# The gate weights' sixteen loads in the first stage of a retention and sliding-window decoder block: which turns issue them, and where in the turn

## Chip, cores and metric

One Trainium2 chip, eight NeuronCores, one launch. Each core handles half of one of the four sequences (4096 tokens, 32 chunks of 128) with all weights. The time is that of the slowest core, in microseconds.

## What is computed

The reference, cut to what matters here:

```python
h = rmsnorm(x, pre_mix_norm)
q_r, k_r, v_r, g_r, q_s, k_s, v_s, gate_r, gate_s = split(h @ w_in)
ret = silu(g_r) * group_norm(retention_chunkwise(q_r, k_r, v_r))
y_r = ret @ w_ret_out
y_s = swa_gqa_sinks(q_s, k_s, v_s, sinks) @ w_swa_out
merged = sigmoid(gate_r) * y_r + sigmoid(gate_s) * y_s
x = x + rmsnorm(merged @ w_out, post_mix_norm)
x = x + rmsnorm(relu(rmsnorm(x, pre_mlp_norm) @ w_up) ** 2 @ w_down, post_mlp_norm)
```

The last 2048 columns of w_in make gate_r and gate_s. They are needed only from the second stage on.

## The kernel before

Every engine's program is written out by hand, with semaphores, in five stages: a prefix (the retention state that the earlier half of the sequence leaves), the first stage (projections, retention, window attention, 32 turns c = 0 to 31, one chunk each), the second stage (gates, output projections, merge, in 16 groups of two chunks), the up and the down projections. The change lies in the first stage.

**TensorE, `pe_first`.** Turn c runs the scores of chunk c between projections of chunk c + 1: `ret_scores`, `win_scores`, `qr` (line 595), `win_scores`, `kr`, `outputs` (L706, L707), `qs`, `ksvs`, `v_lo`, `v_hi` (L601), then `win_out(c)` (L720), `kv(c)` (L730), and last `g_lo` and `g_hi` of chunk c + 1 (L601, sixteen 128x512 matmuls in a row: these sixteen close the turn). `win_out` waits for the transposed probabilities PTs. `kv` takes over the PSUM banks of the retention output, so its head h waits for VectorE's `ret` (L936) of that head.

**GpSimd, `pool_first`.** Turn c does, in this order: `sink_shift` (L1022, waits for the row maxima), two of the five sums of an MLP weight part on even turns or one on odd ones (L1041; parts run until turn 25), in turns 0 to 15 one load of the gate weights (L1061), `group_root` (L1028, L1030: the group norm's power -1/2, which VectorE's `gated` waits for before the four `ret` products), the remaining two sums or two copies (L1046), `pool_root` of chunk c + 3, `state_copy(c + 1)` (L1016). Turns 26 to 29 end with three more loads each (wro twice, wso once, L1076 and L1077).

The gate loads read 128 rows x 1024 float32 and write bfloat16; such a cast is issued from GpSimd's queue (q0 in the profile). Load number n fills k = n // 2, half n % 2 of tile wg (256 KB written). TensorE first reads wg in `pe_gate_r(0, 0)`, which takes the place of `qr` in turn 31 and waits for all sixteen loads.

**The DMA queue of SyncE, `sp_first`** (q1). Turn c issues `probs(c, 0)` and `probs(c, 1)` (L1146: the transposes of the two halves of P into PTs), `keys(c + 1)` (L1139: kdec), `sp_turn(c + 2)` (L1104: the transpose xT that the projections of chunk c + 2 read in turn c + 1), the load of the input rows of chunk c + 4 (L1083), on even turns the next MLP weight part (L1116), then the stores of ret, swa and xT, and on odd turns the store of the part.

Of the kernel before, what the change touches and what calls it, by code (L numbers as in the profile page):

```python
# [84 lines left out]
def build():  # L85
# [291 lines left out]
    def part_at(s):  # L377
        return 64 * (s // 2 + 1) if s < 16 else 512 + 16 * ((s - 16) // 2 + 1)
# [619 lines left out]
    def pool_root(pool, c):  # L998

        ss = fss[(c + 1) % 4]  # L1000
        pool.wait_ge(ac_ss, c + 2)
        if c >= 3:
            pool.wait_ge(ve_xs, c - 2)
        pool.tensor_scalar(out=ss[:, 1:2], in0=ss[:, 0:1], scalar1=EPS, scalar2=None, op0=ALU.add).then_inc(po_ms, 1)
        pool.wait_ge(po_ms, c + 2)
        pool.tensor_tensor(out=ss[:, 2:3], in0=ss[:, 1:2], in1=nhalf[:, 0:1], op=ALU.pow).then_inc(po_rs, 1)

    def pool_first(pool):
        def state_copy(c):
            if c == 0:  # L1010
                pool.wait_ge(ve_S0, 4)
            else:
                pool.wait_ge(ve_S, 4 * c)
            if c >= 2:
                pool.wait_ge(pe_o, 2 * (c - 1))
            pool.tensor_copy(out=Sbf[c % 2][:], in_=S[:]).then_inc(po_sb, 1)  # L1016

        def sink_shift(c):
            pool.wait_ge(ve_mx, 8 * c + 8)
            if c >= 2:  # L1020
                pool.wait_ge(ac_es, c - 1)
            pool.tensor_tensor(out=es[c % 2][:, 0:8], in0=nm[c % 2][:, 0:8], in1=nsink[:], op=ALU.subtract).then_inc(po_es, 1)  # L1022

        def group_root(c):
            pool.wait_ge(ac_gs, 4 * c + 4)
            if c >= 2:
                pool.wait_ge(ve_ret, 4 * (c - 1))
            pool.tensor_tensor(out=gss[c % 2][:, 4:8], in0=gss[c % 2][:, 0:4], in1=c_ge[:], op=ALU.add).then_inc(po_ga, 1)  # L1028
            pool.wait_ge(po_ga, c + 1)
            pool.tensor_tensor(out=gss[c % 2][:, 8:12], in0=gss[c % 2][:, 4:8], in1=nhalf[:], op=ALU.pow  # L1030
                               ).then_inc(po_gn, 1)

        def sums(s, lo, hi):

            if lo == 0:
                pool.wait_ge(ld_win[s % 2], part_at(s))
                if s >= 1:
                    pool.wait_ge(st_wp, 16 * s)
            t = win[s % 2]
            for p, a, b, op in UP_SUMS[lo:hi]:  # L1040
                pool.tensor_tensor(out=wout[:, p - 1, :], in0=t[:, a, :], in1=t[:, b, :], op=op).then_inc(po_wp, 1)  # L1041

        def copies(s):
            t = win[s % 2]
            for p, a in UP_COPIES:
                pool.tensor_copy(out=wout[:, p - 1, :], in_=t[:, a, :]).then_inc(po_wp, 1)  # L1046

        pool_root(pool, 1)

        pool.wait_ge(pe_pS, 1)  # L1050
        pool.wait_ge(ve_pn, 8 * NGX)
        state_copy(0)
        pool_root(pool, 2)
        for c in range(NT):
            s = c // 2
            sink_shift(c)
            if s < NSF:
                sums(s, 0, 2) if c % 2 == 0 else sums(s, 4, 5)
            if c < 16:
                k, hf = divmod(c, 2)  # L1060
                pool.dma_start(out=wg[:, k, hf * 1024:(hf + 1) * 1024],  # L1061
                               in_=w_in_d[k * 128:(k + 1) * 128, 3840 + hf * 1024:3840 + (hf + 1) * 1024]
                               ).then_inc(ld_wg, 16)
            group_root(c)
            if s < NSF:
                sums(s, 2, 4) if c % 2 == 0 else copies(s)
            if c + 3 < NT:
                pool_root(pool, c + 3)
            if c + 1 < NT:
                state_copy(c + 1)  # L1070
            w = c - 2 * NSF
            if 0 <= w < 4:
                if w == 0:
                    pool.wait_ge(st_wp, 16 * NSF)
                for k in (2 * w, 2 * w + 1):
                    pool.dma_start(out=wro[:, k, :], in_=w_ro_d[k * 128:(k + 1) * 128, :]).then_inc(ld_wrs, 16)  # L1076
                pool.dma_start(out=wso[:, w, :], in_=w_so_d[w * 128:(w + 1) * 128, :]).then_inc(ld_wrs, 16)  # L1077
# [995 lines left out]
    with nc.Block() as block:  # L2073
# [24 lines left out]
        @block.gpsimd  # L2098
        def _(pool):
            pool_prefix(pool)  # L2100
            pool_first(pool)
            pool_second(pool)
            pool_up(pool)
            pool_down(pool)
# [60 lines left out]
```

## Time and profile before

| | |
|---|---|
| time, median of 3 runs | 2001.54 us (1998.11 to 2006.95) |
| span of the profiled execution, slowest core (7) | 2001.2 us |
| spans of the eight cores | 1991.5 to 2001.2 us |
| TensorE matmuls busy | 1940.2 us, 97% of the span |
| TensorE granted clock, cores' means | 0.995 to 0.998 |
| VectorE, ScalarE, GpSimd busy | 59%, 42%, 39% |
| the core's 16 DMA engines busy in the first stage (167 to 701 us) | 89% |

No separate time of the profiled execution is given; its span stands for it, 0.3 us below the median. "Idle before, releaser" in the rows is the time in which an engine did nothing just before an instruction, and what ended it. The chain of waits follows the instructions that ended last back from the end of the program: a piece that appears in it was on the path. "DMA to landing" runs from a DMA's issue until its data is there.

### The profile page before, as it was taken

What the parts mean: (1) busy time and instruction counts of PE and PEld (TensorE: products, weight loads), DVE (VectorE), ACT (ScalarE), POOL (GpSimd) and SP (SyncE); (2) the same over time, 40 slices, a digit from 0 to 9 for tenths busy, and PEclk for the clock granted to TensorE, in tenths of its full rate; (3) what the DMA queues carried; (4) which work ended last, traced back from release to release, by engine and by line L of the source; (5) the groups of instructions that cost most, each with busy time, mean ns of one, the idle gap of its engine ahead of it and who ended that gap; (6) DMA issues with size and microseconds to landing.
All of it is one profiled execution on the core that took longest, in us unless ns stands there. A gap on an engine that the chain in (4) does not pass through costs nothing.

```text
span 2001.2 us, 49713 instructions; the slowest of 8 cores (1991.5 to 2001.2 us)
## 1 busy us (share of the span) xinstructions
PE 1940.2 (97%) x16428; PEld 1366.1 (68%) x16428; DVE 1182.2 (59%) x2283; ACT 838.6 (42%) x1820; POOL 786.3 (39%) x1008
## 2 busy tenths in 40 slices
PE   6998999999999999999999999999999999999997
PEld 3556667677777787787877878888888744444443
DVE  4875777777777634444443455666665555555553
ACT  4544555555555423233232336666666511111111
POOL 3403544444442245455522223666663222222221
PEclk9999999999999999999999999999999999999999
DMA  9959898988878996988446547566666874444441
GB/s 173 203 101 164 198 207 196 206 200 199 189 190 157 168 244 171 249 210 205 143 139 170 115 159 242 169 185 185 188 187 197 276 276 169 170 178 169 169 178 64
DMA packets 343578, 368.00 MB, mean 184 GB/s; under 512 B 214816, under 2 KB 269216, under 8 KB 338464
## 3 DMA queue, kind: packets, MB, share of 16 engines
q1 hardware_dynamic: 323712, 324.96, 59.2%
q0 software_dynamic: 15296, 22.55, 8.0%
q10 hardware_dynamic: 4320, 17.30, 2.6%
q8 instruction: 138, 2.26, 0.5%
q14 instruction: 112, 0.92, 0.2%
HBM read 210.87 MB, written 125.83 MB: 168 GB/s over the span
## 4 chain that ended last, share of the span: by engine, by line
PE 81%; DMA 6%; DVE 4%; issue 4%; ACT 3%; SPq 1%; POOL 0%; DVEq 0%; ACTq 0%; POOLq 0%
PE bank L1895 19%; PE bank L1556 12%; PE bank L1217 11%; PE bank L601 10%; PE bank L1210 8%; PE bank L595 7%; PE bank L1272 5%; DMA PTs<-P 2%; PE bank L403 2%; PE bank L413 2%; DMA xb<-xprev 1%; DMA u_s<-uo 1%; DVE uf L1715 1%; ACT P L824 1%; PE bank L720 1%
## 5 line engine op out<-in xcount | busy, mean ns | idle before, releaser
L1556 PE MATMUL bank<-hb,wu 128*128 128x256 bf16 x2560 | 303.7, 272 | 10.7 <-DVE hb L1680 4.6
L1895 PE MATMUL bank<-wv,uc 128*128 128x512 bf16 x1280 | 281.5, 379 | 0.3 <-issue 0.3
L1556 PEld LDWEIGHTS bank<-hb,wu 128*128 128x128 bf16 x2560 | 246.5, 98 | 49.1 <-issue 18.9
L601 PE MATMUL bank<-winA,xT 128*128 128x512 bf16 (+1 forms) x1288 | 247.7, 347 | 1.3 <-issue 1.3
L1217 PE MATMUL bank<-xTg,wg 128*128 128x256 bf16 x2048 | 235.3, 273 | 0.0
L1895 PEld LDWEIGHTS bank<-wv,uc 128*128 128x128 bf16 x1280 | 125.2, 98 | 151.5 <-issue 0.7
L1217 PEld LDWEIGHTS bank<-xTg,wg 128*128 128x128 bf16 x2048 | 200.6, 98 | 27.2
L595 PE MATMUL bank<-xT,winA 128*128 128x128 bf16 x3336 | 202.4, 219 | 1.7 <-DMA xT<-xs 1.7
L595 PEld LDWEIGHTS bank<-xT,winA 128*128 128x128 bf16 x3336 | 189.2, 98 | 9.1 <-issue 1.8
L601 PEld LDWEIGHTS bank<-winA,xT 128*128 128x128 bf16 x1288 | 114.0, 98 | 109.2 <-issue 3.0
L1419 POOL TENSOR_TENSOR mT<-t,t 128x512 bf16<-128x512 f32 x64 | 81.2, 1269 | 193.9 <-DVE t L1378 193.9
L1556 PE MATMUL bank<-hT,wu 128*128 128x256 bf16 x1024 | 132.7, 272 | 1.3 <-ACT ud L1618 1.0
L2037 POOL TENSOR_TENSOR dss<-dss 128x1 f32<-128x1 f32 x32 | 13.5, 423 | 292.6 <-ACT junk L1940 292.6
L824 ACT ACTIVATE P<-bank,nm 128x256 bf16<-128x256 f32 x256 | 105.5, 471 | 47.4 <-DVE nm L918 44.7
L1769 POOL TENSOR_TENSOR uo<-u 128x512 bf16<-128x512 f32 x64 | 68.5, 1070 | 142.8 <-ACT u L1622 142.8
L1210 PE MATMUL bank<-retTg,wro 128*128 128x256 bf16 x1024 | 122.2, 272 | 0.1
L1895 PE MATMUL bank<-wv,uT 128*128 128x512 bf16 x512 | 115.7, 379 | 0.0
L1272 PE MATMUL bank<-wo,mT 128*128 128x512 bf16 x512 | 113.3, 379 | 1.1 <-POOL mT L1419 1.1
L1707 DVE TENSOR_TENSOR ud<-ud,bank 128x512 f32<-128x512 f32 x64 | 44.0, 687 | 115.4 <-ACT ud L1618 95.1
L1375 DVE TENSOR_TENSOR t<-bank,sgr 128x512 f32<-128x512 f32 x64 | 44.2, 691 | 112.6 <-PE bank L1210 112.3
L918 DVE CUSTOM_DVE_ANT_0 bank<-bank,bias,nsink 128x256 f32<-128x256 f32 x256 | 108.7, 487 | 1.6 <-PE bank L691 1.5
L1556 PEld LDWEIGHTS bank<-hT,wu 128*128 128x128 bf16 x1024 | 99.3, 98 | 15.1 <-issue 3.8
(139 smaller groups left out, 3272.1 us busy)
## 6 DMA issues: line engine op xcount, KB each, us to landing
uT<-u_s SPq DMA_DIRECT2D x16, 2048.0 KB, 8.9
u_s<-uo SPq DMA_DIRECT2D x104, 256.0 KB, 3.4
xin<-x SPq DMA_DIRECT2D x32, 512.0 KB, 5.6
xres<-x SPq DMA_DIRECT2D x32, 512.0 KB, 5.6
out<-xres SPq DMA_DIRECT2D x32, 512.0 KB, 3.7
cx<-out SPq DMA_DIRECT2D x16, 1024.0 KB, 4.9
out<-cx SPq DMA_DIRECT2D x32, 512.0 KB, 2.9
wv<-wv_s SPq DMA_DIRECT2D x14, 1024.0 KB, 9.6
```

What stands on the lines that cost most here:

```text
L595: ins = pe.matmul(bank[b][:, t * 128:(t + 1) * 128], lhsT=lhs(k), rhs=xT[c % 3][:, k, :], start=(k == 0), stop=(k == 7))
L601: ins = pe.matmul(bank[b][:, off:off + n], lhsT=xT[c % 3][:, k, :], rhs=winA[:, k, c0:c0 + n], start=(k == 0), stop=(k == 7))
L824: ins = act.activation(out=P[:, half, g * 2 + r, :], in_=bank[(6 if half == 0 else 4) + g][:, r * 256:(r + 1) * 256], func=AF.Exp, scale=- ...
L918: dve.tensor_tensor_reduce(out=s, in0=s, in1=bias[:, h, :], scale=1.0, scalar=nsink[:, h:h + 1], op0=ALU.add, op1=ALU.min, accum_out=nm[c ...
L1210: ins = pe.matmul(bank[b][:, t * 256:(t + 1) * 256], lhsT=w[:, k, c0 + t * 128:c0 + (t + 1) * 128], rhs=src[:, k, :], start=(k == 0), stop ...
L1217: ins = pe.matmul(bank[b][:, t * 256:(t + 1) * 256].rearrange("p (c t) -> p c t", c=2), lhsT=wg[:, k, c0 + t * 128:c0 + (t + 1) * 128], rh ...
L1272: ins = pe.matmul(bank[4 + 2 * cc + ct][:], lhsT=mT[g % 2][:, dt, cc * 128:(cc + 1) * 128], rhs=wo[:, dt, ct * 512:(ct + 1) * 512], start= ...
L1375: dve.tensor_tensor(out=t1[n % 2][:], in0=bank[2][:], in1=sgr[n % 2][:], op=ALU.mult).then_inc(ve_t1, 1)
L1419: pool.tensor_tensor(out=mT[g % 2][:, 2 * j:2 * j + 2, :].rearrange("p k t -> p (k t)"), in0=t1[n % 2][:], in1=t2[n % 2][:], op=ALU.add).t ...
L1556: ins = pe.matmul(bank[b][:, t * 256:(t + 1) * 256], lhsT=wu[q][:, p - 1, k, t * 128:(t + 1) * 128], rhs=rhs(k), start=(first and t == 0 a ...
L1769: pool.tensor_tensor(out=uo[n % 3][:, k, k, :], in0=src[n % 2][:], in1=src[n % 2][:], op=ALU.mult).then_inc(po_q, 1)
L1895: ins = pe.matmul(bank[b][:], lhsT=lhs(k // 2, k % 2), rhs=wv[p][k // 8][:, k % 8, :], start=(first and k == 0), stop=(k == 15), skip_grou ...
```

## The change

The list of turns that issue a gate load is 1, 3, 5, ... 25, then 27, 28, 29 (sixteen turns) in place of 0 to 15, and the load is issued behind `group_root(c)` in place of ahead of it. Which weights a load fills goes by its place in the list.

```diff
+        gate_loads = list(range(1, 27, 2)) + [27, 28, 29]
+
         pool_root(pool, 1)
...
             sink_shift(c)
             if s < NSF:
                 sums(s, 0, 2) if c % 2 == 0 else sums(s, 4, 5)
-            if c < 16:
-                k, hf = divmod(c, 2)
+            group_root(c)
+            if c in gate_loads:
+                k, hf = divmod(gate_loads.index(c), 2)
                 pool.dma_start(out=wg[:, k, hf * 1024:(hf + 1) * 1024],
                                in_=w_in_d[k * 128:(k + 1) * 128, 3840 + hf * 1024:3840 + (hf + 1) * 1024]
                                ).then_inc(ld_wg, 16)
-            group_root(c)
             if s < NSF:
                 sums(s, 2, 4) if c % 2 == 0 else copies(s)
             if c + 3 < NT:
                 pool_root(pool, c + 3)
```

## Rows read from the trace of the kernel before

**Rows 1.** Cores: span from first to last instruction, mean granted TensorE clock.
```profile
core 5: 2000.5 us, clock 0.996
core 7: 2001.2 us, clock 0.996
```

**Rows 2.** Waits of TensorE, core 7, 200.5 to 435.5 us: total, times, longest.
```profile
PE bank L720 <- DMA PTs<-P: 3.5, 6, 1.1
PE bank L730 <- DVE ret L936: 3.4, 9, 0.4
```

**Rows 3.** The chain that ended last, core 7: start us, us, what.
```profile
200.29 3.45 PE bank L601 x16
217.03 3.45 PE bank L601 x16
...
434.90 3.45 PE bank L601 x16
...
627.57 3.45 PE bank L601 x16
...
645.50 3.45 PE bank L601 x16
```

**Rows 4.** The timeline of GpSimd, core 7, turns 3 and 4: start us, us, [idle before].
```profile
227.05 0.65 POOL L1061 DMA_DIRECT2D wg<-w_in  x1
...
228.56 1.04 POOL L1030 TENSOR_TENSOR gss<-gss,nhalf 128x4 f32<-128x4 f32 x1
...
236.25 1.04 POOL L1016 CAST Sbf<-S 128x1024 bf16<-128x1024 f32 x1 [2.88 <-DVE S L967]
...
245.96 0.65 POOL L1061 DMA_DIRECT2D wg<-w_in  x1
...
246.99 1.04 POOL L1030 TENSOR_TENSOR gss<-gss,nhalf 128x4 f32<-128x4 f32 x1
```

**Rows 5.** All issues of the gate loads, core 7: duration ns min/median/max, first and last start.
```profile
L1061 POOL DMA_DIRECT2D wg<-w_in x16: 642/651/656, 176.7 to 428.4; - x16
```

**Rows 6.** Second PTs transpose of turns 3, 19, 28, core 7: issue ns and start, us to landing.
```profile
L1146 SPq DMA_TRANSPOSE PTs<-P x1: 1217/1217/1217, 226.6 to 226.6; - x1
...
DMA to landing us min/median/max: 5.7/5.7/5.7
...
L1146 SPq DMA_TRANSPOSE PTs<-P x1: 1224/1224/1224, 492.7 to 492.7; - x1
...
DMA to landing us min/median/max: 3.3/3.3/3.3
...
L1146 SPq DMA_TRANSPOSE PTs<-P x1: 3573/3573/3573, 637.1 to 637.1; - x1
...
DMA to landing us min/median/max: 7.1/7.1/7.1
```

**Rows 7.** DMA queues, core 7, 229.0 to 231.5 us: packets, MB, share of 16 engines' time.
```profile
q0 software_dynamic: 101, 0.21, 83.3%
q1 hardware_dynamic: 96, 0.02, 4.8%
```

**Rows 8.** The xT transpose of turn 4, core 7, to landing; TensorE's timeline where it is read.
```profile
L1104 SPq DMA_TRANSPOSE xT<-xs x1: 1367/1367/1367, 246.0 to 246.0; - x1
...
DMA to landing us min/median/max: 6.1/6.1/6.1
...
254.40 1.79 PE L595 MATMUL bank<-xT,winA 128*128 128x128 bf16 x29
```

**Rows 9.** Waits of TensorE, core 7, 182 to 200.5 us (turn 1).
```profile
PE bank L595 <- DMA xT<-xs: 1.7, 1, 1.7
```

**Rows 10.** The chain that ended last, core 5: the rows that close turns 0 and 15.
```profile
178.93 4.10 PE bank L601 x16
...
432.91 3.45 PE bank L601 x16
```

**Rows 11.** The timeline of GpSimd, core 7, turn 28: the group norm's root.
```profile
639.10 1.04 POOL L1030 TENSOR_TENSOR gss<-gss,nhalf 128x4 f32<-128x4 f32 x1
```

## The prediction, made before the changed kernel was run

> **What bounds the kernel now.** First the cores: core 7 (2001.2 us) and core 5 (2000.5 us) set the time [rows 1]. Then the chain of waits of core 7, for the sixteen L601 matmuls that close each turn of the first stage: their starts are a ruler [rows 3]. Turns 16 to 27, which have no gate load, run from 434.90 to 627.57 us, 192.67 us for twelve, 16.06 us a turn. Turns 2 to 15, which have one load each, run from 200.29 to 434.90 us, 234.61 us for fourteen, 16.76 us a turn. TensorE's work is the same in both. So the loads' turns carry 234.61 - 14 x 16.06 = 9.8 us too much, and 16.06 us is what TensorE needs without waits.
>
> Third, TensorE's waits between 200.5 and 435.5 us [rows 2]: it waits for PTs, the transposed probabilities, and for VectorE's `ret`, 6.9 us in all (the rest of the 9.8 us lies in weight loads and restarts around the waits). Between 435.5 and 612 us this view lists no wait at all. The two kinds belong to different turns. On even turns GpSimd's two sums end late, the load's issue follows directly (245.96 us, 0.65 us), and the root starts behind it (246.99 us) [rows 4]: everything behind it, VectorE's four `ret` and TensorE's `kv`, is 0.65 us late, and a turn such as 200.29 to 217.03 us takes 16.74 us, 0.68 us more. On odd turns one sum precedes the load (227.05 us), and the root would wait for ScalarE's squares anyway [rows 4]. There the harm is in the DMA engines: in turn 3 the second PTs transpose, issued at 226.6 us, lands after 5.7 us; in turn 19, without a load, after 3.3 us [rows 6]. From 229.0 to 231.5 us the load's queue q0 has 83.3% of the engines' time and the transposes' queue q1 4.8% [rows 7]. So a load starts about 2.0 us behind its issue, takes the engines for about 2.5 x 0.833 / (0.833 + 0.048) = 2.4 us, and transposes in flight are late by those 2.4 us (5.7 - 3.3).
>
> **The change, part by part.** Issuing costs the same: sixteen issues of 0.65 us (642 to 656 ns) [rows 5] before and after, 10.4 us of GpSimd, now behind the root. Past the root stand two copies, `pool_root` and `state_copy`; ahead of `state_copy` GpSimd waits 2.88 us for VectorE's state in turn 3 [rows 4], which covers 0.65 us. Without that cover the 0.65 us would come back in `outputs` of the next turn. No wait is added, and no other queue's order changes.
>
> Even turns 2 to 14 lose their load and become like even turns 16 to 26, which hold 16.06 us: about 0.7 us each, 7 turns.
>
> Odd turns 3 to 15 keep a load, but 2.5 us later: the root's end is at 228.56 + 1.04 = 229.6 us, so the engines are taken from about 231.6 us. An undisturbed second transpose issued at 226.6 us has landed at 229.9 us. What is late next is the transpose of xT: in turn 4 a load issued at 245.96 us, beside the xT issue at 246.04 us, made it land after 6.1 us, at 252.1 us, and TensorE read it at 254.40 us, 2.3 us later [rows 4, 8]. The new place in odd turns stands as far behind the turn's start as that one did in even turns, so this row prices it: nothing, with 2.3 us to spare. Together turns 2 to 15 give back all of the 9.8 us. The bounds: 9.8 us, and 4.9 us (7 x 0.7) if only the even turns gain.
>
> Turns 0 and 1: the load of turn 0 goes. In turn 1 TensorE waits 1.7 us for xT, whose transpose was issued while that load had the engines [rows 9]. Bounds 0 and 2.4 us (a load's whole stay); I take 1.7 us, the wait itself. Turns 17 to 25 get five loads in odd turns, priced as above at nothing.
>
> Turns 27, 28, 29 are another matter. The loads of wro and wso that end turns 26 to 29 already hold up PTs: turn 28 takes 645.50 - 627.57 = 17.93 us [rows 3], and the second transpose of turn 28, issued at 637.1 us, lands after 7.1 us, at 644.2 us [rows 6], and TensorE goes on with it at once. The root of turn 28 ends at 640.1 us [rows 11], so a load behind it takes the engines from 642.1 us, inside that landing. Price: 2.4 us, on the path. For turn 29, which also follows three late loads, no row decides: between 0 and 2.4 us I take 1.2 us. Turn 27 held 16.06 us before, so its transposes had some room: 0, with 2.4 us as the other bound. Sum for these turns 3.6 us on core 7, bounds 0 and 7.2 us.
>
> **Sum.** Core 7: 2001.2 - 9.8 - 1.7 + 3.6 = 1993.3 us. Core 5: its rows closing turns 0 and 15 stand 253.98 us apart [rows 10], 15 x 16.06 = 240.9 us, so 13.1 us are to be had; I price its three late loads at 2 us each, within the same bounds of 0 and 2.4 us: 2000.5 - 13.1 + 6.0 = 1993.4 us. The later stages are TensorE's own work and pass the gain on. The profiled span is 0.3 us below the median of the runs, so I say 1993.5 us against 2001.54 us, 0.4% faster. 0.5% (10 us) is about what a measurement of this kernel can tell from no change; this forecast lies just inside it.
>
> The page "DMA: Bandwidth & Descriptors" of the Trainium skill, section "Anatomy of one DMA — SWDGE (gpsimd) path", fits a transfer by 2.0 us plus its bytes at 436 GB/s, an estimated 0.6 us of engine time for 256 KB. By it my one and a half stays on core 7 would cost 0.9 us, an estimate, and the sum would be 1990.6 us, close to the first rival below. The trace has 2.4 us of engine time for one load, so the sum keeps that.
>
> **Rivals.**
>
> *The late loads cost nothing (chance 0.27).* On a core where the PTs of turns 27 to 29 have landed when the new load arrives, nothing is stalled. For it: the overlap is small (landing 644.2 us, load from 642.1 us in turn 28), and turns 2 to 15 run faster then, which moves the transposes of one core against the loads of its neighbours. Against: the overlap is there in the one turn that has rows. It gives 2001.2 - 11.5 = 1989.7 us, faster by over 0.5%.
>
> *The late loads cost more (0.14).* Each of the three stalls the transposes for its full 2.4 us on the slowest core: 2001.2 - 11.5 + 7.2 = 1996.9 us.
>
> *Odd turns gain nothing (0.09).* The load behind the root still meets PTs, because they land later than in turn 19 when the core's DMA engines are fuller. Only the even turns gain, 4.9 us: 2001.2 - 4.9 + 3.6 = 1999.9 us. Against: turns with a load at this place (the even ones) have no wait for PTs.
>
> *A wait for xT takes the place (0.05), slower than before.* Loads behind the root stall kdec and xT of the next turn instead. It decides from the point where xT lands more than 8.4 us after its issue (254.40 - 246.04). If it took a full stay more than in turn 4, 6.1 + 2.4 = 8.5 us, nothing yet would show; with two stays, 10.9 us, TensorE would wait 2.5 us in each of thirteen odd turns: 32.5 us, and 2001.2 - 11.5 + 3.6 + 32.5 = 2026 us. At half of that it would still be 2010 us. For it: DMA engines are 89% busy in the stage. Against: the 2.3 us to spare in turn 4 [rows 8].
>
> **How the numbers follow.** Forecast 0.45, rivals 0.27, 0.14, 0.09 and 0.05. The forecast's own range is 1991.5 to 1996 us (the 0 and 2.4 us of turn 29 and the bounds of turn 1). The range 1988 to 2000.5 us takes in the first three rivals with about 1.5 us for the difference between runs. Faster by over 0.5% (below 1991.5 us): the first rival and a little of the forecast, 0.29. Slower by over 0.5%: 0.03, the last rival. The rest 0.68.
>
> **What would show it.** Turns 2 to 26 closing every 16.05 to 16.1 us on every core; the list of TensorE's waits from 200.5 to 435.5 us empty of `ret` and of PTs; second PTs transposes of odd turns landing after 3.1 to 3.5 us; no wait for xT in turn 1; turn 28 of the slowest core at about 20 us, with a wait for PTs, or at most 18 us if the first rival holds. Wrong would be: odd turns still above 16.5 us, a wait of L595 for xT in many turns, or a gain of the first stage that the second does not pass on.

## The result, and the profile after

| | before | after |
|---|---|---|
| median of 13 runs each, taken side by side | 2004.53 us | 2000.08 us |
| span of the profiled execution, slowest core | 2001.2 us | 1998.5 us |
| spans of the eight cores | 1991.5 to 2001.2 us | 1984.4 to 1998.5 us |

The ratio of the runs is 0.9978, 95% interval 0.9969 to 0.9988: 4.4 us faster (2.4 to 6.2), where 8 us were forecast. The three runs known before the prediction had their median at 2001.54 us; more runs put the kernel before up to 3 us higher, so the ratio is what counts. Disturbed runs (the cores of a die at a lower granted clock), which the two medians above still hold, are left out of the ratios, and the means below leave out four runs more (one each of e4 and e10, two of the kernel before) in which two to four cores had a mean granted clock of 0.98 to 0.99.

The cores of the changed kernel, with span and mean granted clock; beside [rows 1], core 5 is 3.7 us shorter, and another core is now the last:

```profile
core 1: 1998.5 us, clock 0.994
core 5: 1996.8 us, clock 0.996
core 6: 1984.4 us, clock 0.997
```

The chain that ended last, core 1 of the changed kernel (start us, us, what), the rows that close the turns, as in [rows 3]:

```profile
214.55 3.45 PE bank L601 x16
230.60 3.45 PE bank L601 x16
246.66 3.45 PE bank L601 x16
...
474.24 3.45 PE bank L601 x16
490.29 3.45 PE bank L601 x16
507.35 3.45 PE bank L601 x16
...
603.97 3.45 PE bank L601 x16
620.02 3.45 PE bank L601 x16
640.24 5.42 PE bank L601 x16
658.25 3.45 PE bank L601 x16
675.14 3.45 PE bank L601 x16
```

Three things are to be seen. Early turns that took 16.7 us now take 16.05 (214.55 to 230.60 to 246.66). Some even turns in the middle are longer: turn 20, from 490.29 to 507.35 us, takes 17.06 us, where turns 16 to 27 had 16.06 before. And turn 28 takes 20.22 us (640.24 - 620.02), turn 29 18.01 us.

Single turns vary from core to core, so the experiments are read by a budget of the first stage. For every core, the distance from the start of `win_out` (L720) in one turn to its start in the next is taken from the trace, 16.05 us are subtracted, and the excess is summed over groups of turns and averaged over the eight cores. A distance counts for the later of its two turns, so what `kv` waits at the end of a turn counts for the next one. Means of this kind stand in the table further down. Before: 2.5 us in turn 1, 9.3 in turns 2 to 15, 0.1 in turns 16 to 26, 1.5 in turns 27 to 30. After: 0.8, 3.0, 1.3 and 2.0. The stage from turn 0 to turn 31 went from 510.4 to 504.6 us as a mean, 5.8 us less. The rest of the program is the same within its scatter (1309.3 and 1308.8 us). So the later stages passed the gain on, and the missing part was lost inside the first stage. The cores differ much in these two profiles: turns 2 to 15 went from 9.9 to 2.8 us on core 7 and from 12.6 to 5.1 us on core 5, and core 1 gave back in turns 28 and 29 what it had gained.

### The profile page after: what moved, and what is told of

Its sections match the earlier page's. It is cut to its first block, busy times and chain, and to the rows that moved or that the text cites. A ratio compares the mean times of both kernels' runs of the same rounds, so it can differ in the third digit from the quotient of the medians.

```text
span 1998.5 us, 49713 instructions; the slowest of 8 cores (1984.4 to 1998.5 us)
## 1 busy us (share of the span) xinstructions
PE 1940.5 (97%) x16428; PEld 1367.8 (68%) x16428; DVE 1175.3 (59%) x2283; ACT 838.0 (42%) x1820; POOL 783.8 (39%) x1008
## 4 chain that ended last, share of the span: by engine, by line
PE 75%; DMA 8%; DVE 5%; issue 4%; ACT 3%; SPq 2%; POOL 2%; DVEq 0%; ACTq 0%; POOLq 0%
PE bank L1897 19%; PE bank L1558 12%; PE bank L1219 11%; PE bank L1212 8%; PE bank L601 7%; PE bank L1274 5%; PE bank L595 5%; DMA xT<-xs 2%; DMA wu_s<-wout 2%; PE bank L403 2%; PE bank L413 2%; DMA xb<-xprev 1%; DMA PTs<-P 1%; ACT P L824 1%; DVE uf L1717 1%
```

## Where the odd turns' loads strike now

Turns 19 and 20 of core 1 show it. GpSimd's timeline (start us, us, engine, line; idle before and its releaser in brackets):

```profile
482.88 0.21 POOL L1022 TENSOR_TENSOR es<-nm,nsink 128x8 f32<-128x8 f32 x1 [5.30 <-DVE nm L918]
...
485.76 1.02 POOL L1030 TENSOR_TENSOR gss<-gss,nhalf 128x4 f32<-128x4 f32 x1
486.73 0.66 POOL L1064 DMA_DIRECT2D wg<-w_in  x1
487.39 1.17 POOL L1046 CAST wout<-win 128x512 bf16<-128x512 f32 x2
...
498.93 0.21 POOL L1022 TENSOR_TENSOR es<-nm,nsink 128x8 f32<-128x8 f32 x1 [5.08 <-DVE nm L918]
501.10 2.48 POOL L1041 TENSOR_TENSOR wout<-win 128x512 bf16<-128x512 f32 x2 [1.97 <-DMA wu_s<-wout]
503.55 0.19 POOL L1028 TENSOR_TENSOR gss<-gss,c_ge 128x4 f32<-128x4 f32 x1
503.88 1.03 POOL L1030 TENSOR_TENSOR gss<-gss,nhalf 128x4 f32<-128x4 f32 x1
```

In turn 19 the load stands behind the root, as intended. In turn 20 the first sum, which should follow `sink_shift` at once, waits 1.97 us for the store of the previous weight part. The transposes and the store of turn 19 (issue ns and start; us to landing below each): the second PTs, xT, and the store of the part:

```profile
L1148 SPq DMA_TRANSPOSE PTs<-P x1: 1216/1216/1216, 483.8 to 483.8; - x1
...
DMA to landing us min/median/max: 3.2/3.2/3.2
...
L1106 SPq DMA_TRANSPOSE xT<-xs x1: 1215/1215/1215, 486.5 to 486.5; - x1
...
DMA to landing us min/median/max: 7.1/7.1/7.1
...
L1133 SPq DMA_DIRECT2D wu_s<-wout x1: 1168/1168/1168, 494.1 to 494.1; - x1
...
DMA to landing us min/median/max: 6.9/6.9/6.9
```

And SyncE's queue in the same turn, then the same three issues of this core and turn before the change:

```profile
486.55 1.22 SPq L1106 DMA_TRANSPOSE xT<-xs  x1
...
493.69 0.33 SPq L1110 DMA_DIRECT2D xT_s<-xT  x1
494.11 1.17 SPq L1133 DMA_DIRECT2D wu_s<-wout  x1
```
```profile
492.88 1.22 SPq L1104 DMA_TRANSPOSE xT<-xs  x1
...
498.11 0.38 SPq L1108 DMA_DIRECT2D xT_s<-xT  x1
498.59 1.10 SPq L1131 DMA_DIRECT2D wu_s<-wout  x1
```

PTs is undisturbed (3.2 us; 5.7 us in turn 3 before [rows 6]). xT lands at 493.6 us, and TensorE reads it only at about 494 us, so no wait of TensorE for xT shows. But SyncE's store of xT waits for the same landing, and the store of the part is queued behind it: 7.6 us behind the issue of the transpose (494.11 - 486.55), 5.7 us before the change (498.59 - 492.88). In the odd turns 17 to 25 of all cores, xT lands 5.9 us after its issue (median; 3.1 us before). Issued at 494.1 us, landed at 501.0 us, the store holds GpSimd's sums of turn 20. The sums hold the root, the root VectorE's `ret`, and `ret` TensorE's `kv`, which the timeline of TensorE in turn 20 shows:

```profile
506.19 0.38 PE L730 MATMUL bank<-v,kdec 128*128 128x256 bf16 x2 [0.29 <-DVE ret L936]
506.97 0.38 PE L730 MATMUL bank<-v,kdec 128*128 128x256 bf16 x2 [0.41 <-DVE ret L936]
```

The wait for `ret` that the change took out of even turns comes back into them by a detour over SyncE's queue. Over all cores, between 200 and 610 us, GpSimd waits for this store 53 times, 6.6 us a core (6 times, 0.3 us, before); TensorE waits for `ret` 2.0 us a core (3.3 before), for xT 0.8 us (none before) and for PTs never (2.8 before).

## The experiments

All ran on the chip beside the kernel before. "Mean" is the mean span of all cores over the runs kept for it, which is steadier (standard error 0.3 to 0.8 us) than the time of the slowest core; the kernel before has 1996.7 to 1997.3 us there. The four columns on the right are the budget of one profile each; e2 and e11, the same kernel twice, differ by 0.9 us in turn 1 and by 0.2 us in the other columns.

| kernel | ratio to before, 95% interval | mean, us | turn 1 | 2 to 15 | 16 to 26 | 27 to 30 |
|---|---|---|---|---|---|---|
| before | 1 | 1996.9 | 2.5 | 9.3 | 0.1 | 1.5 |
| the change | 0.9978 (0.9969 to 0.9988) | 1992.0 | 0.8 | 3.0 | 1.3 | 2.0 |
| e1 turns only | 0.9999 (0.9990 to 1.0008) | 1997.1 | 1.6 | 3.4 | 3.6 | 4.6 |
| e2 place only | 0.9964 (0.9951 to 0.9978) | 1990.2 | 2.8 | 3.0 | 0.1 | 1.0 |
| e11, e2 again | 0.9963 (0.9951 to 0.9975) | 1989.9 | 1.9 | 3.2 | 0.2 | 0.8 |
| e3 none late | 0.9986 (0.9975 to 0.9997) | 1991.6 | 1.0 | 2.8 | 1.9 | 1.2 |
| e4 store first | 0.9974 (0.9945 to 1.0003) | 1987.9 | 0.8 | 1.7 | 0.8 | 4.1 |
| e5 before, store first | 0.9985 (0.9962 to 1.0008) | 1995.6 | 2.1 | 8.8 | 0.0 | 1.5 |
| e6 pairs | 0.9991 (0.9965 to 1.0017) | 1995.2 | 0.8 | 10.0 | 1.3 | 0.3 |
| e7 turns 1 to 16, store first | 0.9959 (0.9934 to 0.9984) | 1988.4 | 1.4 | 1.4 | 0.2 | 2.4 |
| e8 as e7, wro and wso spread | 0.9945 (0.9921 to 0.9969) | 1986.7 | 1.0 | 1.0 | 0.2 | 0.8 |
| e9 three late | 0.9983 (0.9971 to 0.9995) | 1992.3 | 3.4 | 2.4 | 0.1 | 2.5 |
| e10 six late | 0.9989 (0.9976 to 1.0002) | 1992.7 | 2.4 | 2.2 | 0.1 | 3.2 |
| e12 even turns | 0.9959 (0.9945 to 0.9973) | 1988.7 | 1.2 | 2.6 | 0.7 | 1.0 |
| e13 as e12, with both repairs | 0.9955 (0.9941 to 0.9969) | 1987.0 | 1.4 | 0.7 | 0.5 | 1.2 |

**The two halves of the change, alone.** e1 has the new turns with the load ahead of the root, e2 the old turns with the load behind it:

```diff
 e1, on the changed kernel
-            group_root(c)
             if c in gate_loads:
                 ...
+            group_root(c)
 e2, on the changed kernel
-        gate_loads = list(range(1, 27, 2)) + [27, 28, 29]
+        gate_loads = list(range(16))
```

> The new list of turns, but the load again ahead of the group norm's root. Theory A (the two harms are separate: the issue ahead of the root on even turns, the collision with the PTs transposes on odd turns): even turns 2 to 26 are free of the load, odd turns 1 to 25 all collide, 13 of them in place of 8; TensorE waits for PTs in most odd turns from 1 to 25, about 0.6 us each, so it is 3 to 5 us slower than the changed kernel, close to the kernel before (ratio to it 0.999 to 1.001). Rival B (only the spreading over more turns matters, not the place): as fast as the changed kernel, ratio 0.998.

> Loads in turns 0 to 15 as before, but behind the root. Theory A: the root is on time on even turns and PTs are clear on odd ones, so turns 2 to 15 lose their 0.7 us each but for what the later store of the weight part gives back (about 0.3 us on even turns), and turns 28 to 30 stand as before the change: as fast as the changed kernel or 1 to 3 us faster, ratio 0.996 to 0.998. Rival B: as slow as the kernel before, ratio 1.000.

The place is the whole gain: e2 alone is at 0.9964, better than both parts together, and e1 alone is at 1. In e1 the waits for `ret` are gone (0.1 us a core), and PTs is waited for 51 times, 4.9 us a core; its slowest core, between 200 and 610 us:

```profile
PE bank L720 <- DMA PTs<-P: 9.3, 9, 1.9
```

So both harms that the prediction read in the trace of before were there, and rival B, the spreading by itself, falls. In e2 no wait for PTs is left between 200 and 610 us, but `ret` is still waited for 1.8 us a core (3.3 before), and GpSimd waits for the store of the part there too (5.5 us a core), so the detour belongs to the place and not to the new turns. Spreading, with three of the loads late, costs something besides, since e2 beats the change by 2 us in the mean.

**The late loads.** e3 moves the loads of turns 27, 28 and 29 to 4, 12 and 20. e9 and e10 start from e2 and move three or six loads late; e11 is e2 once more, beside them.

```diff
-        gate_loads = list(range(1, 27, 2)) + [27, 28, 29]
 e3
+        gate_loads = sorted(list(range(1, 27, 2)) + [4, 12, 20])
 e9
+        gate_loads = list(range(13)) + [27, 28, 29]
 e10 (a turn that stands twice issues two)
+        gate_loads = list(range(10)) + [27, 27, 28, 28, 29, 29]
```

> The changed kernel, with the three loads of turns 27, 28, 29 moved to the even turns 4, 12, 20, behind the root. If the late loads cost what was predicted (3.6 to 6 us on the slowest core), turns 28 to 30 fall back to the excess of before (about 1.5 us as a mean of the cores) and the time falls by 3 to 5 us against the changed kernel, ratio to before 0.9955 to 0.9965. If they cost only the 0.5 us that the mean over the cores shows, the ratio stays at 0.9975 to 0.998.

> Loads behind the root in turns 0 to 12 and 27 to 29: the place-only kernel with three of its loads moved late. If a late load costs what the prediction took (1.2 to 2.4 us on a slow core, 3.6 us for the three), turns 27 to 30 carry 3 us or more as a mean of the cores where the place-only kernel has 1.0, and the mean of the cores rises by 2 us. If the late loads mostly miss the PTs transposes (the 0.5 us seen in the changed kernel), turns 27 to 30 carry 1.0 to 2.0 us and the time is within 1 us of the place-only kernel.

> Loads behind the root in turns 0 to 9 and two in each of turns 27, 28 and 29. Two stays of 2.4 us behind the root reach from 5.9 to about 10.7 us into the turn: a PTs transpose that lands late is met for sure, and xT is late. If late loads cost at all, it is more than double that of three: turns 27 to 30 carry 4 us or more. If they still carry less than 2 us, the late loads cost nothing and the spread between the cores in these turns comes from the wro and wso loads alone.

> The place-only kernel again, beside the two with late loads on the same chip: mean of the cores 1990 us, turns 27 to 30 carry 1.0 us as a mean, first stage as before; the difference to its first run is what one profile can't tell apart.

e9 against e11, on one chip: the mean rises from 1989.9 to 1992.3 us, the ratio from 0.9963 to 0.9983, 0.0020 x 2004 = 4.0 us on the slowest core. Turns 27 to 30 carry 2.5 us in place of 0.8. Three more (e10) add 0.4 us to the mean, less than its error; that the cost would more than double, as was expected, fails. e3 missed the 3 to 5 us that were expected of it: against the change its ratio is no better (0.9986 and 0.9978, with overlapping intervals) and its mean only 0.4 us lower, although its turns 27 to 30 carry 1.2 us in place of 2.0; its turns 2 to 26 carry 4.7 in place of 4.3. The two comparisons, 0.4 and 2.4 us, are not settled against each other; the one from e9 has its control beside it.

One profile's budget of turns 27 to 30 does not settle it either: the kernels without a gate load there carry from 0.3 us (e6) to 2.4 us (e7). All profiles taken together say more. Where three or six loads stand behind the root in these turns (the change, e4, e9, e10), they carry 2.9 us as a mean; in the eight profiles without a gate load there and with wro and wso as before, 1.2 us. So the late loads cost about 1.7 us as a mean of the cores, with an error of about 0.5. The cost comes in rare long stops: of 2 us or more for PTs in turns 27 to 30 there are nine in those four profiles and six in e1, whose late loads stand ahead of the root, against one in the ten profiles without a gate load there.

What such a stop looks like is to be seen on core 1 of the changed kernel. The chain around turn 28:

```profile
629.84 8.26 DMA PTs<-P
638.34 1.04 PE bank L720 x16
639.38 0.85 PE bank L730 x4
```

and its stretches 625 to 638, 638 to 645 and 645 to 660 us (busy time of the engines, then the granted clock, DMA share and GB/s):

```profile
625.00:638.00 13.00, 10.15 (x129) 7.70 (x126) 7.42 (x24) 8.10 (x23) 3.03 (x7) 0.97 1.09 147
638.00:645.00 7.00, 6.66 (x34) 3.38 (x35) 3.04 (x10) 0.60 (x1) 2.66 (x4) 0.56 0.42 130
645.00:660.00 15.00, 15.00 (x189) 11.23 (x187) 10.85 (x35) 7.58 (x22) 2.02 (x5) 1.00 1.00 123
```

The second transpose of turn 28 lands after 8.3 us, with the engines full of wro, wso and then the gate load. TensorE stands still for 3.2 us, and then the granted clock is 0.56 for the next 7 us, nearly all of it at 1.2 GHz: the sixteen closing matmuls take 5.42 us where they take 3.45 at 2.4 GHz, 2.0 us lost on top of the wait. Before the change TensorE's wait in turn 28 of core 7 was 1.7 us, and the sixteen behind it took 3.45 us [rows 3]. In e9 the last core has the same picture:

```profile
621.28 3.45 PE bank L601 x16
...
631.04 8.48 DMA PTs<-P
...
641.74 5.37 PE bank L601 x16
```

The second loss does not follow every long stop. In e1, TensorE of core 5 stops for 3.10 us in turn 27, and the sixteen matmuls behind it run as fast as ever. Its timeline has

```profile
626.45 0.66 PE L720 MATMUL bank<-vs,PTs 128*128 128x65 bf16 x16 [3.10 <-DMA PTs<-P]
```

and in its chain:

```profile
626.45 0.66 PE bank L720 x16
627.10 0.44 PE bank L730 x4
627.54 3.45 PE bank L601 x16
```

**The detour over SyncE's queue.** e4 puts the store of the part ahead of the store of xT; e5 does so in the kernel before; e6 issues two loads behind the root in each odd turn from 1 to 15 and none elsewhere:

```diff
 e4 on the changed kernel, e5 on the kernel before
-            if c + 2 < NT:
-                sp_xT_store(sp, c + 2)
             if c % 2 == 1 and c // 2 < NSF:
                 sp_part_store(sp, c // 2, wout)
+            if c + 2 < NT:
+                sp_xT_store(sp, c + 2)
 e6, the turns of the load
-            if c in gate_loads:
-                k, hf = divmod(gate_loads.index(c), 2)
+            for n in (2 * (c // 2), 2 * (c // 2) + 1) if c % 2 == 1 and c < 16 else ():
+                k, hf = divmod(n, 2)
```

> The changed kernel, with SyncE's store of the MLP weight part ahead of its store of xT on odd turns. If the 0.32 us that even turns now lose come from the part store, which stands behind a wait for the late xT, they vanish: GpSimd's sums no longer wait for the store, TensorE's waits for ret between 200 and 610 us fall from 1 to 4 us a core to below 0.5 us, and the mean first stage is 2 to 3 us shorter than in the changed kernel (ratio to before about 0.9965). If they come from something else, nothing changes.

> The kernel before, with SyncE's store of the weight part ahead of its store of xT, and nothing else. Theory A (that order matters only when the load stands behind the root on odd turns and makes xT late): no change, ratio 0.999 to 1.001, mean of the cores within 1 us of the kernel before. Rival C (the order helps by itself, whatever the loads do): ratio 0.998 or less, as much as it gave on top of the changed kernel.

> Two gate loads behind the root on each odd turn from 1 to 15, none elsewhere: the stay in the DMA engines doubles in eight turns. Theory A: xT lands some 2.4 us later than in the changed kernel, past its reading in many of the eight turns: TensorE waits for xT in four or more of them, 1 us or more each, GpSimd waits for the part's store on most even turns; the mean of the cores is 3 to 8 us longer than in the changed kernel. Rival D (the late xT of single turns is chance, not the load's stay): one wait for xT a core as before, and the mean of the cores as in the changed kernel.

e4 cuts GpSimd's waits for the store from 6.6 to 2.4 us a core, TensorE's for `ret` from 2.0 to 0.9 us, and turns 2 to 26 from 4.3 to 2.5 us: the detour is the cause of at least 1.8 of the 4.3 us. The ratio, 0.9974 with a wide interval, does not show it, and in the profile turns 27 to 30 carried 4.1 us, with half-clock stretches on four of the cores. But that execution was the longest of the seven in the mean. Over the seven the mean is 1987.9 us (error 0.8), 4.1 us below the changed kernel (1992.0, error 0.5) and level with e7, so the time followed after all, by more than the 2 to 3 us expected. (e4 has three late loads and e7 none, so between these two their cost does not show; the error of the comparison is 1 us.) e5 leaves the budget as it is (8.8 and 9.3 us in turns 2 to 15). Its mean is 1.1 us below the 1996.7 us of the kernel before beside it, with an error of 0.6 us, and the interval of its ratio takes in 1. So rival C is not needed, though a gain of 1 us is not excluded.

e6 is the strong dose. Its slowest core, between 200 and 610 us:

```profile
POOL wout L1041 <- DMA wu_s<-wout: 12.1, 7, 2.9
PE bank L595 <- DMA xT<-xs: 6.0, 4, 1.9
PE bank L730 <- DVE ret L936: 3.7, 9, 1.1
```

With the stay doubled TensorE waits for xT 27 times over the eight cores (8 in the changed kernel), and for `ret` 4.7 us a core. That is 3.4 times a core, a little under the four that were expected. The mean is 3.2 us longer than in the changed kernel, at the lower end of what theory A said, although no load is late here (0.3 us in turns 27 to 30). The late xT is the load's doing.

The page "DMA: Bandwidth & Descriptors" of the Trainium skill, section "Queues, rings and completion order", says that each DMA engine goes round between the queues that have work for it, a packet at a time. The trace agrees as far as it goes: from 229.0 to 231.5 us the two queues moved nearly the same number of packets, 101 and 96 [rows 7]. But turns by packet are not equal shares of time or bytes: the load's packets carried 0.21 MB and took 83.3% of the engines' time, those of the other queue 0.02 MB and 4.8%. So beside a load of this kind the transposes advance little, and in turn 3 the delay, 2.4 us, was as long as the prediction's estimate of the load's stay from these rows.

**Which turns.** e7 takes turns 1 to 16, with e4's order of the stores. e12 puts thirteen loads on even turns and three on odd ones, without that order:

```diff
 e7, with the stores as in e4
+        gate_loads = list(range(1, 17))
 e12
+        gate_loads = sorted(list(range(2, 27, 2)) + [1, 3, 5])
```

> Loads behind the root in turns 1 to 16, the part's store ahead of xT's store. Theory A: turn 0 free of its load (2 us less than the place alone), turns 17 to 30 as in the kernel before, the even turns' waits for ret gone: mean of the cores 1987 to 1989 us where the kernel before has 1997, ratio 0.995. If the even turns' loads now hold up something that odd ones don't, turns 2 to 16 keep more than 2 us of excess and the ratio is 0.9965, as for the place alone.

> Loads behind the root in the even turns 2 to 26 and in turns 1, 3 and 5, none in turns 0 and 27 to 29. Theory A' (a load behind the root costs about 0.35 us on an odd turn, because xT lands late ahead of the part's store, and nothing on an even one; it costs in turns 27 to 29; turn 0 free gives 1.5 us): turns 2 to 26 carry about 1 us as a mean of the cores (4.3 in the changed kernel, 3.2 in the place-only one), mean of the cores 1987 to 1988.5 us, ratio 0.995 to 0.996. Rival E (a load costs the same on every turn): turns 2 to 26 carry 4 to 5 us and the mean of the cores is 1991 us or more.

e7 comes to 1988.4 us as foreseen. Its turns 2 to 26 carry 1.6 us, so even turns hold up nothing that odd ones don't. In e12 GpSimd waits for the store 27 times; counted by turn in GpSimd's timelines, 19 of them are in turns 2, 4 and 6, behind the three odd loads, and 8 in the nine even turns from 8 to 24, where the changed kernel has 41. So a load on an even turn does not make that detour. But turns 2 to 26 still carry 3.3 us, where theory A' said 1 and rival E 4 to 5: turns 2, 4 and 6 have 19 such waits (12 in the changed kernel), and about 1 us is not accounted for by any wait that the profile lists (the kernel before has 9.4 us there and 6.2 us of listed waits). A' holds for the wait, not for the size.

**The best version.** e8 is e7 with the loads of wro and wso spread over their turns, e13 the same with the turns of e12:

```diff
             group_root(c)
+            w = c - 2 * NSF
+            if w == 0:
+                pool.wait_ge(st_wp, 16 * NSF)
+            if 0 <= w < 4:
+                pool.dma_start(out=wro[:, 2 * w, :], ...)
...
                 pool_root(pool, c + 3)
+            if 0 <= w < 4:
+                pool.dma_start(out=wro[:, 2 * w + 1, :], ...)
             if c + 1 < NT:
                 state_copy(c + 1)
...
             if 0 <= w < 4:
-                ... both wro loads
                 pool.dma_start(out=wso[:, w, :], ...)
```

> As the kernel with turns 1 to 16, and the three loads (wro, wro, wso) that end each of turns 26 to 29 issued one behind the root, one behind the input rows' root, one at the end. Theory A (the excess of turns 27 to 30 is the same collision of a queue of loads with the PTs transposes): the 1.5 us that these turns carry as a mean of the cores, up to 4 us on single cores, fall below 0.5 us, and the cores differ less: ratio 0.001 lower than with turns 1 to 16 alone. If the loads behind the root make xT late instead, waits of L595 for xT appear in turns 27 to 30 and nothing is gained.

> The same turns, with the part's store ahead of xT's store and the wro and wso loads spread over their turns. Theory A': turns 2 to 30 carry 1 us or less in all, the best of the series, mean of the cores 1985.5 to 1986.5 us, ratio 0.994. Against it: the load of turn 26 stands beside the first of the spread ones, and a wait for PTs or xT in turn 27 would show it.

e8 is at 0.9945: 2003 x 0.0055 = 11 us below the kernel before, with a mean of 1986.7 us, 5.3 us below the changed kernel. Turns 27 to 30 carry 0.8 us (below 0.5 expected) in place of the 2.4 us of e7, and waits for the store are nearly gone (0.4 us a core). The spread between cores is 3.1 us (standard deviation; 4.2 in e7 and in the changed kernel). e13 missed what was expected: it carries 2.4 us in turns 2 to 30 where 1 us or less was said, its mean of 1987.0 us is no better than that of e8, and the sign against it is there, waits for xT in turn 27 on four cores (0.2 to 1.4 us). Between these two kernels the turns that carry the loads make no difference that the runs show.

## Why the prediction was partly right, and the step that failed

**What bounded the kernel:** right. The ruler of closing rows gave 9.8 us on core 7; the mean over the cores is 9.3 us, and it lay in the two waits named: e1 takes away the one for `ret` and leaves PTs, e2 takes away PTs and the issue ahead of the root. On the changed kernel's odd turns 3 to 15 the second PTs transposes land after 3.3 us as a median (5.6 before), though single ones after up to 5.0 us, above the 3.1 to 3.5 us foreseen.

**Turns 0 and 1:** right in size, in part by luck. 1.7 us were taken as TensorE's wait for xT; turn 1 went from 2.5 to 0.8 us, 1.7 us as a mean. But the waits for xT fell only from 0.5 to 0.2 us a core, and did not vanish as foreseen. Those for `ret` at the end of turn 0 fell from 0.8 us to nothing, which the prediction had not counted; the rest is in no listed wait.

**The load behind the root on odd turns, "nothing, with 2.3 us to spare":** this step failed, and it is the largest error of the sum. The row for xT was priced by TensorE's reading of xT alone. It was not asked who else waits for that landing: SyncE's store of xT does, with the store of the weight part queued behind it, and that store is what GpSimd's sums of the next turn wait for. The even turn that served as the precedent could not show it, because the part is stored on odd turns only. The sentence "no other queue's order changes" was true and beside the point: the order stayed, but an entry in it became late. Turns 2 to 26 keep 4.3 us as a mean where 0.1 was expected: a gain of 5.1 us where the forecast's sum has 9.8. By this mechanism the five loads in turns 17 to 25 are a cost too (1.3 us against 0.1 before, 1.2 us more), which were priced at nothing.

**Turns 27 to 29:** the mechanism was right, the size for cores 7 and 5 was not. 3.6 us on core 7 and 6 us on core 5 were taken; in turns 27 to 30 of the profile after, both carry less than before (1.3 for 2.4 us, 1.9 for 3.7). The cost fell on core 1 (7.0 us in these turns, 0.1 before). As a mean of the cores it is about 1.7 us by all profiles, 2.4 us by the runs of e9 and e11 (4.0 us on the slowest core), 0.4 us by those of e3. Which core pays changes from execution to execution, so a sum for one core from its own rows was more exact than it could be. The first rival (late loads free) does not hold on a core that meets the stop, and the slowest core is such a one. The prediction's 0.9 us for its one and a half stays, worked out from the Trainium skill's page "DMA: Bandwidth & Descriptors", section "Anatomy of one DMA — SWDGE (gpsimd) path", is an estimate that these runs do not confirm: 1.7 us as a mean is more, and the 0.4 us of e3 is less.

**The sum:** in the mean over the cores the stage gained 5.8 us in the profiles. Over all runs the mean span fell by 4.9 us (1996.9 to 1992.0), but the slowest core stands 6.1 us above the mean, where it stood 4.4 to 5.3 us above it before, and the slowest core is the time: 4.4 us were left. Two errors of opposite sign met, a cost of 4.3 us taken as nothing and late loads priced higher than their mean; that the result still lay within 0.5%, the case given 0.68, was in part luck. As a gain, the second rival (late loads at their full price, 2001.2 - 1996.9 = 4.3 us) has the measured size, though it had the odd turns free, and the third (1.3 us) has not; PTs did come free on odd turns. The fourth, a wait for xT that takes the place of the one removed, named the right transpose and in the main the wrong waiter, and a time far from the measured one (2010 to 2026 us).

## What to carry to other kernels

When a transfer gets later, list every instruction that waits for its landing, the stores on the DMA-issuing queue too, and what is queued behind them; a reader with room to spare says nothing of the others. Take the precedent for a new place from a turn that does the same work, the stores included. Moving the load to another place within the turn gave the whole gain (e2), and the new turns, three of them late, cost 2 us. Keep bulk loads away from turns in which other loads already delay transposes, since a long stop of TensorE can be paid twice. And when the time is that of the slowest of eight cores, price a rare stop by how often any core meets it, not from one core's rows.

## What was not expected of the hardware

A stop of TensorE of 3.2 us was followed by a granted clock of 0.56 over 7 us, and 16 matmuls of 512 columns took 5.42 us in place of 3.45; behind a stop of 1.7 us, and in e1 behind one of 3.10 us, they kept their speed. So the length of the stop alone does not tell; what else decides is open. Six loads in turns 27 to 29 cost only 0.4 us more than three in the mean (e10); that it counts whether PTs is met at all, and not how long the loads stay, would explain it but is not shown. Two loads back to back behind the root made turns 2 to 15 carry 10.0 us, as much as the original order (9.3), although neither stood ahead of a root and PTs was waited for only three times.
